# A transformer layer in one kernel: no barriers between its stages, the last stage's first operands loaded during attention, denominator matmuls issued in groups

## The edit

The two inner barriers go. Buffers of stage 5 that must be filled early have their own space beside attention's (`wa2` has one buffer instead of two to pay for it, and shares it with `xt5`); the others reuse attention's space after `wait_A_left`. The first `mix` block, the gains and two tiles of x are loaded during attention. `PT` has 8 buffers instead of 6, and `count` issues up to three steps together. The 24 matmuls `L980` ahead of attention go. The gate sums are computed after the first score tiles have been issued, in other PSUM banks. In stage 1 VectorE's copy of the values moves ahead of the rotary turn for two of four tiles, and ScalarE's squares are spread differently. The last attention output (31) is scaled in stage 5.

```diff
-                            if ti >= 2 and tb + 2 < NB:
-                                square(4 * (tb + 2) + 2 * ti - 4)
-                                square(4 * (tb + 2) + 2 * ti - 3)
+                            if tb + 2 < NB:
+                                for i2 in ((), (0,), (1, 2), (3,))[ti]:
+                                    square(4 * (tb + 2) + i2)
...
                         dve.tensor_reduce(out=ss10[i][:], in_=sqb[:].rearrange("p (h d) -> p h d", h=10), axis=AX.X, op=ALU.add).then_inc(dve_r, 1)
+                        if ti >= 2:
+                            values(p)
...
-                        m = cv_place[("v", p)]
-                        dve.wait_ge(pe_v, p + 1)
-                        if ti == 0 and tb >= 2:
-                            dve.wait_ge(v_out[tb % 2], 64 * (tb // 2))
-                        dve.tensor_copy(v_st[tb % 2][:, :, ti, 0:128], ps[6 + m % 2][:, :].rearrange("p (h d) -> p h d", h=4)).then_inc(dve_v, 1)
+                        if ti < 2:
+                            values(p)
...
-                PT = [sb(p2, "PT%d" % i, [128, 1024], BF16) for i in range(6)]
+                PT = [sbA("PT%d" % i, [128, 1024], BF16) for i in range(8)]
...
+                den_at, held = {}, []
+                for T in range(NS):
+                    held.append(T)
+                    kind, I = fill_at(T)
+                    empty = T < T0 - 1 or (kind == "third" and I not in third)
+                    if empty or T % 16 == 15 or held[0] <= T - 2:
+                        den_at[T], held = held, []
...
                     def count(T):
-                        o = T // 16
-                        if T % 16 == 0 and o >= 1:
-                            pe.wait_ge(dve_dsb, o)
-                        for r in range(4):
-                            e, g = r // 2, 2 * T + r % 2
-                            mm = pe.matmul(ps[6][32 * r:32 * r + 32, :], ones_b[:], PT[g % 6][:, e * 512:(e + 1) * 512], start=(T % 16 == 0), stop=(T % 16 == 15))
-                        mm.then_inc(pe_PV, 1)
+                        if T not in den_at:
+                            return
...
+                        for Tq in den_at[T]:
+                            if Tq % 16 == 0 and Tq:
+                                pe.wait_ge(dve_dsb, Tq // 16)
+                            for r in range(4):
+                                e, g = r // 2, 2 * Tq + r % 2
+                                mm = pe.matmul(ps[6][32 * r:32 * r + 32, :], ones_b[:], PT[g % 8][:, e * 512:(e + 1) * 512], start=(Tq % 16 == 0), stop=(Tq % 16 == 15))
+                        mm.then_inc(pe_den, len(den_at[T]))
...
-                    for w in range(24):
-                        pe.matmul(ps[6][:, :], ident[:], KT[:, (w % 8) * 512:(w % 8 + 1) * 512], start=True, stop=True)
-                    for g in range(3):
-                        scores(g)
+                    pe.wait_ge(act_T, 2 * NT)
+                    scores(0)
+                    pe.wait_ge(act_qk, 2 * NT)
+                    scores(1)
+
+                    pe.wait_ge(act_conv, 8 * NB)
+                    pe.wait_ge(act_gate, 3)
+                    for d, tri in ((0, triu), (1, tril)):
+                        pe.matmul(ps[7 - d][:, 0:128], tri[:], LP[:, d].rearrange("p c h -> p (c h)"), start=True, stop=True).then_inc(pe_gate, 1)
+                    pe.wait_ge(act_fm, 12 * NB)
+                    pe.matmul(ps[5][:, 0:256], ones_f[:], LP[:].rearrange("p d c h -> p (d c h)"), start=True, stop=True).then_inc(pe_gate, 1)
+                    scores(2)
...
+                    def exp(g):
+                        T, sl = g // 2, g % 2
+                        act.wait_ge(pe_S, g + 1)
+                        if T >= 4:
+                            act.wait_ge(pe_den, T - 3)
+                        act.activation(out=PT[g % 8][:], in_=psall[:, sl * 1024:(sl + 1) * 1024], func=AF.Exp, scale=0.125).then_inc(act_exp, 1)
...
+                        if T == 330:
+                            sp.wait_ge(gv_out, 32)
+                            sp.dma_start(out=g1b[:], in_=gv_s[0:1, :].broadcast_to([128, 1024])).then_inc(g1_in, 16)
+                            sp.dma_start(out=g2b[:], in_=gv_s[1:2, :].broadcast_to([128, 1024])).then_inc(fng_in, 16)
+                            sp.dma_start(out=fngb[:], in_=fng_d).then_inc(fng_in, 16)
+                        if T == 350:
+                            sp.wait_ge(ada_row, 12)
+                            for i in range(2):
+                                sp.dma_start(out=xt5[:, i * 1024:(i + 1) * 1024], in_=x_d[i * 128:(i + 1) * 128, :]).then_inc(x5_in[i], 16)
+                        if T == 480:
+                            for i in range(2):
+                                sp.wait_ge(yst_out[i], 16 * 2)
+                            sp.wait_ge(y4_out[0], 16 * 7)
+                            sp.dma_start(out=mb[:], in_=mixv[:, :, 0:512]).then_inc(mb_in, 16)
...
+                def wait_A_left(eng):
+                    eng.wait_ge(pe_den, NS)
+                    eng.wait_ge(dve_y4, 16)
+                    eng.wait_ge(pool_hq, 48)
+                    for i in range(2):
+                        eng.wait_ge(y4_out[i], 16 * 8)
...
+                    wait_A_left(sp)
+                    for n in range(2):
+                        load_w(n)
+                    spread_rec(31)
+                    for tt in range(2, 4):
+                        load_x5(tt)
+                    for n in range(2, 4):
+                        load_w(n)
+                    store_y(31)
...
-                for eng in (pe, act, dve, pool, sp):
-                    join(eng, 2)
```

More of the change, by code:

```diff
@@ L159, in build @@
                 raw = [sb(p1, "raw%d" % i, [128, 8, 516], BF16) for i in range(2)]
[L160 to L163, removed]
+                xp = [sb(p1, "xt%d" % i, [128, 1024], F32) for i in range(4)]
+                xnp = [sb(p1, "xn%d" % i, [128, 1024], BF16) for i in range(4)]
+                junkp = sb(p1, "junk", [128, 1024], BF16)
+                ssp = sb(p1, "ss", [128, NT], F32)
                 rstd = sb(p1, "rstd", [128, NT], F32)
@@ new lines, in build @@
+                q_t = [sbA("q_t%d" % i, [128, 4, 512], BF16) for i in range(2)]
+                PT = [sbA("PT%d" % i, [128, 1024], BF16) for i in range(8)]
+                QK = [sb(pA, "QK%d" % i, [128, 2, 1024], BF16) for i in range(3)]
+                Vo = [sb(pA, "Vo%d" % i, [128, 8, 129], BF16) for i in range(3)]
+                Kb = [sb(pA, "Kb%d" % i, [128, 1024], BF16) for i in range(3)]
+                Vb = [sb(pA, "Vb%d" % i, [128, 8, 129], BF16) for i in range(3)]
+                sig = [sb(pA, "sig%d" % i, [128, 1024], BF16) for i in range(2)]
@@ new lines, in build @@
+                Ktf = [sb(pA, "Ktf%d" % i, [128, 8, 128], BF16) for i in range(2)]
+                Ktb = [sb(pA, "Ktb%d" % i, [128, 8, 128], BF16) for i in range(2)]
+                Cf = sb(pA, "Cf", [128, 4, 129], BF16)
+                Cb = [sb(pA, "Cb%d" % i, [128, NT, 129], BF16) for i in range(2)]
+                Pf = [sb(pA, "Pf%d" % i, [128, 129], F32) for i in range(2)]
+                Pb = [sb(pA, "Pb%d" % i, [128, 129], F32) for i in range(2)]
+                Sm = [[sb(pA, "Sm%d%d" % (d, i), [128, 128], BF16) for i in range(2)] for d in range(2)]
@@ new lines, in build @@
+                Hraw = [sb(pA, "Hraw%d" % i, [128, 8, 2, 129], F32) for i in range(2)]
+                hf = sb(pA, "hf", [128, 8, 128], F32)
+                hb = sb(pA, "hb", [128, 8, 128], F32)
+                rr = sb(pA, "rr", [128, 8, 2], F32)
+                ssh = sb(pA, "ssh", [128, 8], F32)
+                hn = sb(pA, "hn", [128, 8, 128], BF16)
+                y4 = [sb(pA, "y4%d" % i, [128, 1024], BF16) for i in range(2)]
+                wa2_in, out_in, bw_in, sig_in = sem("wa2_in"), sems("out_in", 3), sems("bw_in", 3), sems("sig_in", 2)
@@ L775, in sp_stage2 @@
                     load_bw(1)
-                    for T in range(NS + 16):
+                    for T in range(NS):
                         if T >= 16 and T % 16 == 0:
@@ new lines, in act_stage2 @@
+                    act.wait_ge(pool_kv, 2 * NT)
+                    for d in range(2):
+                        act.activation(out=LP[:, d], in_=GT[:, :, 4 + 8 * d:8 + 8 * d], func=AF.Exp, scale=-1.0).then_inc(act_gate, 1)
+                    act.wait_ge(act_gate, 2)
+                    act.activation(out=LP[:], in_=LP[:], func=AF.Ln, bias=1.0).then_inc(act_gate, 1)
+                    exp(0)
+                    exp(1)
+                    for d in range(2):
+                        act.wait_ge(dve_gate, d + 1)
+                        act.activation(out=EBs[:, d], in_=ps[7 - d][:, 0:128].rearrange("p (c h) -> p c h", h=4), func=AF.Exp, scale=-1.0,
+                                       bias=lns[:, 0:1]).then_inc(act_gate, 1)
@@ L1007, in dve_stage2 @@
                 def dve_stage2():
+                    for d in range(2):
```

(122 more changed lines are left out.)

684 lines of the change are left out of this document (277 added, 407 removed).

## The program it belongs to

```python
mod = silu(c) @ w_ada + b_ada
sh1, sc1, g1, sh2, sc2, g2 = split(mod, 6)
h = modulate(rms_norm(x, norm_mix_g), sh1, sc1)
q_a, k_a, v_a, qk_m, v_m, o_m, gates = split(h @ w_in)
y_attn = attention(rope(rms_norm(q_a)), rope(rms_norm(k_a)), v_a)      # softmax over 4096 keys
y_mem = bidirectional_mlstm(silu(conv(qk_m)), v_m, o_m, gates)
x = x + g1 * (concat(y_attn, y_mem) @ w_out)
h = modulate(rms_norm(x, norm_ffn_g), sh2, sc2)
x = x + g2 * ((silu(h @ w_gate) * (h @ w_up)) @ w_down)
return rms_norm(x)
```

## Baseline

| what | us |
|---|---|
| time before, median of 3 runs | 2674.14 (2672.94 to 2771.25) |
| profiled execution | 2674.44 |
| its span, slowest core | 2672.8 |
| TensorE busy | 2450.3 (92%) |
| ScalarE busy | 1370.9 (51%) |
| VectorE busy | 1061.6 (40%) |
| GpSimd busy | 483.1 (18%) |

### Profiler output for the unedited kernel

One profiled execution on the slowest core, in us unless ns is written; L12 is line 12 of the kernel. 1 busy time (PEld: TensorE's weight loads), 2 busy tenths in 40 slices (PEclk: granted clock), 3 DMA queues, 4 the chain that ended last, 5 costly groups with the idle time before them and its releaser, 6 DMA issues.

```text
span 2672.8 us, 45339 instructions; the slowest of 8 cores (2652.0 to 2672.8 us)
## 1 busy us (share of the span) xinstructions
PE 2450.3 (92%) x14894; PEld 1028.1 (38%) x14894; DVE 1061.6 (40%) x1957; ACT 1370.9 (51%) x1739; POOL 483.1 (18%) x754
## 2 busy tenths in 40 slices
PE   3899989989999999989999957999999999999997
PEld 1344444422333333323333313444444444444443
DVE  1655555411135545545554412233333333242422
ACT  1244444489999889989999941121212121212121
POOL 1222222211114323323322201000000000000100
PEclk9899999999999999999999978999999999999999
DMA  9432221131434542342331028434343443434341
GB/s 186 96 100 74 78 78 53 67 91 40 94 73 89 94 94 55 87 59 71 73 69 41 28 79 191 132 123 149 112 143 119 140 122 130 131 121 138 116 149 48
DMA packets 153474, 262.86 MB, mean 98 GB/s; under 512 B 32480, under 2 KB 66528, under 8 KB 152032
## 3 DMA queue, kind: packets, MB, share of 16 engines
q1 hardware_dynamic: 135296, 205.30, 26.2%
q0 software_dynamic: 17952, 54.67, 11.2%
HBM read 251.21 MB, written 58.11 MB: 116 GB/s over the span
## 4 chain that ended last, share of the span: by engine, by line
PE 71%; ACT 13%; issue 5%; DMA 4%; DVE 4%; SPq 0%; ACTq 0%; POOLq 0%; DVEq 0%; POOL 0%; another core or an unknown queue 0%
ACT s_PT L1005 12%; PE psall L1293 11%; PE psall L1317 11%; PE psall L1311 11%; PE psall L884 7%; PE psall L897 5%; PE psall L358 5%; PE psall L1273 4%; PE psall L906 3%; PE psall L376 3%; PE psall L389 2%; DMA s_win<-w_in 2%; PE psall L365 2%; DMA s_fngb<-fngb 1%; DMA s_convb<-convbT 1%
## 5 line engine op out<-in xcount | busy, mean ns | idle before, releaser
L1005 ACT ACTIVATE s_PT<-psall 128x1024 bf16<-128x1024 f32 x1024 | 955.8, 1057 | 65.4 <-PE psall L884 53.5
L884 PE MATMUL psall<-s_q_t,s_KT 64*128 64x512 bf16 x2048 | 401.7, 385 | 33.6 <-ACT s_PT L1005 26.0
L1362 ACT ACTIVATE s_sg<-psall 128x512 f32<-128x512 f32 x176 | 104.9, 596 | 477.6 <-PE psall L1311 468.6
L1317 PE MATMUL psall<-s_h2T,s_wut 128*128 128x512 bf16 x1408 | 334.8, 381 | 6.2 <-DVE s_hid L1422 6.2
L1311 PE MATMUL psall<-s_h2T,s_wgt 128*128 128x512 bf16 x1408 | 334.8, 381 | 1.4 <-DVE s_h2T L1393 1.4
L897 PE MATMUL psall<-s_PT,s_Vaug 128*64 128x512 bf16 x2048 | 320.6, 393 | 0.6 <-ACT s_PT L1005 0.6
L1293 PE MATMUL psall<-s_wdT,s_hid 128*128 128x512 bf16 x1408 | 309.8, 379 | 0.9 <-DVE s_hid L1422 0.9
L1422 DVE TENSOR_TENSOR s_hid<-s_sg,psall 128x512 bf16<-128x512 f32 x176 | 120.8, 687 | 463.9 <-PE psall L1317 447.3
L884 PEld LDWEIGHTS psall<-s_q_t,s_KT 64*128 64x128 bf16 x2048 | 112.0, 92 | 332.5 <-issue 296.9
L906 PE MATMUL psall<-s_PT,s_ones_b 128*32 128x512 bf16 x2048 | 205.3, 391 | 4.2 <-issue 4.2
L1317 PEld LDWEIGHTS psall<-s_h2T,s_wut 128*128 128x128 bf16 x1408 | 138.2, 98 | 174.2 <-issue 9.6
(11 more groups left out here) (163 smaller groups left out, 2597.4 us busy)
## 6 DMA issues: line engine op xcount, KB each, us to landing
s_wgt<-wg_s SPq DMA_DIRECT2D x176, 256.0 KB, 2.7
s_wut<-wu_s SPq DMA_DIRECT2D x176, 256.0 KB, 2.7
s_xt<-x SPq DMA_DIRECT2D x64, 512.0 KB, 6.8
out<-s_x2t POOLq DMA_DIRECT2D x32, 512.0 KB, 3.0
qk_s<-s_qk_st SPq DMA_DIRECT2D x64, 128.0 KB, 1.8
s_wa<-w_ada POOLq DMA_DIRECT2D x32, 256.0 KB, 5.5
s_rb<-rec_s SPq DMA_DIRECT2D x64, 128.0 KB, 3.0
s_QK<-qk_s SPq DMA_DIRECT2D x32, 256.0 KB, 5.9
```

The source lines that it names most:

```text
L884: mm = pe.matmul(ps[2 * sl + e][:, :], KT[hp:hp + 64, kt * 128:(kt + 1) * 128], q_t[qb % 2][hp:hp + 64, pr, :], start=True, stop=True)
L1005: act.activation(out=PT[g % 6][:], in_=psall[:, sl * 1024:(sl + 1) * 1024], func=AF.Exp, scale=0.125).then_inc(act_exp, 1)
L1317: mm = pe.matmul(bu[:, :], wut[n % 4][:, k * 128:(k + 1) * 128], h2T[:, k, :], start=(k == 0), stop=(k == 7))
L1362: act.activation(out=sg[n % 2][:], in_=ps[2 * (j % 2)][:, :], func=AF.Silu).then_inc(act_sg, 1)
```

## Forecast, written ahead of the run

It took TensorE to bound stage 1 and stage 5, and ScalarE's exponentials to be busy 955.8 us in attention with TensorE nearly as full; 20 + 9 + 20 + 36 = 85 us off 2674 gave 2589, predicted as 2590 us, range 2560 to 2632.

## Timing with the edit

The edit hardly moved the run time (+0.49%).

The change made the kernel slightly slower: 2686.91 us median (2684.2 to 2690.41) against 2674.14 us (2669.28 to 2674.49), a ratio of 1.0049 with a 95% interval of 1.0034 to 1.0064.

A forecast was written before the change was run, and what follows sets the result against it.

The forecast's parts named there:

- 20 us in stage 1: Stage 1: copying the values before the rotary turn cuts TensorE's 27.2 us wait for VectorE; 20 us taken off.
- 9 us at the first barrier: First barrier: without the 24 matmuls that compute nothing (7.97 us) and the drain, exponentials start about 9 us sooner.
- 20 us in attention: Attention: grouped denominators spare matmul shape changes and shorten first and second steps; 20 us off, not the 53.5 of score waits.
- 36 us at the second barrier: Second barrier: loads of mix and last gain move into attention; of 78 us about 42 stay, 36 taken off.
- the late release: Attention: groups of three delay PT's release; the exponential two steps on may wait some 0.3 us per group, an estimate.
- The strongest way to the other side: Attention: groups of three make ScalarE wait 0.4 us or more in 171 groups, 68 us; about 2650 us; within 2%: 0.14.
- the 42 us that were to stay: Second barrier: first block's projection, norms, transposes and the weight loads beside w_down stay, about 42 us.

## Review

### Why the prediction was wrong

It forecast 2590 us, 85 us less than before, and the kernel became some 12 us slower. It added four gains: 20 us in stage 1, 9 us at the first barrier, 20 us in attention and 36 us at the second barrier. Three had the right sign; the third did not, and it was larger than the others together.

**The main cause: grouping the softmax denominators' matmuls made attention 73.3 us longer (1011.4 to 1084.7 us), where 20 us less were forecast.** Without the groups, and with all else of the change, the kernel took 2610.4 to 2610.8 us, and attention 1005.9 us. The groups alone, put into the kernel before, made it 2744.16 us (ratio 1.0262), with 1085.8 us of attention. Two mechanisms make up the loss.

- The larger is the late release of the PT buffers, which hold the exponentials. The exponential two steps after a group writes the buffer of the group's oldest step, and the only signal comes after all twelve matmuls. ScalarE stood still 135 times for it, mostly for 0.49 us, 76.4 us in all. With each step signalled by itself and no matmul moved, attention fell by 41.9 us; with two more buffers, which takes the wait away altogether, by 51.9 us (by the medians of the eight cores, 41.5 and 43.7 us).
- The smaller is the burst itself. The kernel keeps only two score tiles in PSUM, so TensorE can't run ahead. A burst of 0.8 us with a piece of mLSTM work behind it brings the next scores late. With ten buffers ScalarE waited for scores 91 times, 69.6 us; without groups 41 times, 43.8 us. That leaves attention 26.9 us longer than without groups (29.9 us by the medians of the cores). Groups of two, 1025.2 us, lie between.

The step that failed was the weighing of this term. The prediction named the late release and guessed that it "may" cost 0.3 us for each group, but set no cost against a gain; it measured 0.49 us in the steady stretch and 0.57 us in the mean. Over the 171 groups that it counted (a third of 512 steps; the code makes 140 groups of three) even 0.3 us is 51 us, so to forecast 20 us less it had to credit the grouping with some 70 us. There was nothing like that to be had. The row that it leaned on said that exponentials waited 53.5 us for scores, but 8.7 us of that lay ahead of the first one, and of the 44.8 us inside attention 38.9 us were still there with the groups in. The sum was wrong by 93 us in this term alone. Grouping did shorten the denominators' matmuls (153.0 us busy instead of 205.3), but TensorE as a whole was busy only 16.6 us less over attention, and it waited for ScalarE 86.5 us in front of the scores, where it had waited 26.0. In the steady stretch ScalarE paces attention: without groups it ran 37 exponentials in a row without a pause, 34.17 us, and TensorE's work fitted beside them.

A pause also cost more than its own length here. An exponential takes 1.03 to 1.05 us by itself, and six in a row 5.61 us, so the next starts about 0.91 us after the last: each pause gives up one such overlap as well. That fits 64 us of added waits inside attention (from 56.7 to 121.1) with 8.0 us of added busy time (955.8 to 963.8). The Trainium skill, ScalarE: Activation LUTs, in What ACT_TABLE_LOAD costs, says that back-to-back activations overlap by about 93 ns; here the trace shows some 0.13 us for this shape ((6 x 1.04 - 5.61) / 5), the same effect and somewhat larger.

**The strongest way to the other side** that the prediction named, groups that make ScalarE wait 0.4 us or more each for 68 us in all, is the one that happened, with 76.4 us. It was given the time "about 2650" us, though 2589 + 68 is 2657, and the gain of 20 us in attention, which was not there, stood in that sum too. The range ended at 2632, short of either.

**Stage 1** was to give 20 us. About 45 us came: the last pair of feature matmuls started at 523.65 us before and at 478.50 after. The forecast counted only TensorE's wait for VectorE's copy of the values, 27.2 us in all. That term was right: the seven waits shrank to 3.7 us, a gain of 23.5 us. Two more gains stood beside it that the forecast put at nothing:

- 12.7 us came with TensorE's granted clock. The same 280 convolution matmuls were busy 78.3 us before and 65.6 us after. Behind six of the seven waits before (3.82 to 4.27 us each), 20 of them took 6.17 to 7.37 us, at a granted clock of 0.60 to 0.73 in the mean of that stretch; behind the seven short waits after (0.27 to 0.72 us), they took 4.55 us each time, at 1.00. Not every long wait cost the clock: behind one of 3.82 us it stayed at 1.00 and the 20 took 4.55. Over the stage the granted clock rose from 0.95 to 1.00. ScalarE did not hold these matmuls up; it waited for them.
- 6.1 us came from the wait for ScalarE's output gate (9.3 to 3.2 us). That fits the new spread of ScalarE's squares, but no run separates the copy from the squares.

**The first barrier** was to give 9 us and gave about 3 (47.9 us to the first exponential less the 45.2 us of stage 1). The 7.97 us of matmuls that compute nothing did go. But a store of the convolution's output, which took 10.07 us where such stores take 1.8 (the median of the run), now stands in the chain at 485.39 us, ahead of the last convolutions. Just before it start loads that the barrier had held back until 543.8 us and later: four of adaLN weights, 256 KB each, from 482.66, and the first 512 KB of attention's queries at 483.73, on the store's own queue. That they are the reason was not tested.

**The second barrier** was to give 36 us. From the last exponential to the last store it gave 19.9. The mechanism held: `mix`, the gains and two tiles of x no longer stand in the chain. But the 42 us that were to stay were 49.8. And the forecast took 1644.12 us, where FFN matmuls run without a gap, for their beginning: the kernel before had already done 40 of them by then, the first at 1627.0, and from 1644.12 to the last store it needed 1022.1 us, while the changed kernel needed 1030.5 us from its first one. That is 8.4 us of the 36 which could not be had. The other 7.8 us of the shortfall (49.8 less 42) have another reason, which the forecast missed: without the barrier the `w_down` stream starts at the same moment as the last denominators' round trip. The round trip's transfers took 7.16, 9.40 and 7.02 us, where they had taken 1.29, 1.99 and 1.44, and the x tiles stood behind them on the same queue. With the stream held back until the round trip was over, the last two took 2.0 and 1.42 us, and the first FFN matmul came 8.1 us sooner; then one weight load took 16.55 us, and of the gain 4.8 us were left (a single run). So the stream is the cause of the slow transfers, and moving it moves the collision. By the Trainium skill, DMA: Bandwidth & Descriptors, section Queues, rings and completion order, each DMA engine takes turns between its queues by whole packets; the trace agrees so far as tiny transfers on one queue grew about fivefold beside a stream on another (1.99 to 9.40 us, for one); no run here looks at the turns themselves.

### What to carry to other kernels

When work is batched on an engine that does not set the pace, look first at what it holds: a buffer freed at the end of a batch is freed late by the length of the batch, and the pacing engine pays. Signal each piece as it is done, or add buffers, and where few results fit ahead (two score tiles here) keep the burst shorter than the slack. A prediction that names such a cost should multiply it out and set it beside a gain that a row shows, not beside one that is hoped for. When a wait goes, look at the clock behind it too: here the shorter waits gave 23.5 us themselves, and 12.7 us came with the higher clock behind them. And where a barrier goes, list what will now start at the same moment: a large stream can fall on a chain of small transfers.

### What was not expected of the hardware

In the changed kernel 13.6 us pass from the issue of the last store to the end of the span, in the kernel before 6.6, though that store takes 2.9 us in both and nothing but its landing shows in the trace. The same 13.6 us stand in the runs without groups (2591.0 to 2604.6 us) and with each step signalled alone (2627.1 to 2640.7), and 6.6 us in the run of before with groups alone (2735.9 to 2742.5). So it belongs to another part of the change than the grouping; which one stays open.
